# Loading the x tiles from two queues: four of the eight issued by ACT instead of SP

## The chip, the cores and the metric

The kernel runs on all 8 cores of one Trainium2 chip. Each core runs the same program on its own tokens, without talking to the others. The metric is the device time in microseconds of the slowest core. The engines of a core are called PE (TensorE), DVE (VectorE), ACT (ScalarE), POOL (GpSimd) and SP (SyncE). SP, ACT and POOL can each issue DMA transfers; all of them are carried out by the core's 16 DMA engines.

## The reference, cut to what matters

One inference step of a hybrid flow-matching block: a context of 128 tokens and 1024 latent tokens, width 1024, in float32. What the opening of the kernel computes is this:

```python
xs = x_sample + grid_pos_embed(rows, x_sample.dtype)[None]
mod = jax.nn.silu(c) @ w_ada + b_ada
shift1, scale1, gate1, shift2, scale2, gate2 = jnp.split(mod, 6, axis=-1)
h = rms_norm(x, norm_g[0]) * (1 + scale1) + shift1      # rms over the 1024 channels of a token
z = h @ w_in
# then: Fourier, pooling and mLSTM branches on z, gates, w_out, a second norm and a SwiGLU
```

## The kernel before, in words

**Tiling.** Seven cores take 148 latent tokens each as their own, the eighth takes the context. But every core loads all 1024 tokens of its group, since the mixers need them. x is held with channels on the partitions: eight tiles `x[:, k]` of 128 channels by 1024 tokens, 512 KB each, 4 KB in each partition (`KT` = 8).

**The opening.** For each k in order, VectorE adds the position table to tile k (L1173; `pos_g` for the first four tiles, `pos_w` for the last four). ScalarE squares the sum into `sq` (L868), a ring of four buffers, and copies the core's own columns to `x_own` (L869). TensorE multiplies the squares by a matrix of ones (L489, in `sum_squares`), two halves of 512 columns for each tile, and so sums the squares over all channels in two PSUM banks. Only when all eight tiles are summed does VectorE take the diagonal (L1186, L1188), ScalarE the root (L871), VectorE the inverse; TensorE spreads it over the partitions again (L573). Beside this the modulation vector `mod` is built from `w_ada` and Silu(c): in part by VectorE (`ada_step`, L1075 and L1078), in part by TensorE (`ada_direct`, L520). The first h tile (L847, ScalarE) needs both. `keep_up` (L499) multiplies matrices whose result nobody reads.

**The queues.** SP's program is nearly all DMA issues. It begins with `pos_g`, then x tiles 0 to 3, `pos_w`, x tiles 4 to 7, then the first blocks of `w_ada` into `ada_first` (L446, 1 MB each), then the stream of all weights through a ring of buffers (L474), where each issue may wait until the buffer's last user is done. POOL issues the small vectors (`vec`, which holds c, at L1417). ScalarE's program begins with the wait for `vec`, the Silu (L861) and a dummy Sqrt that loads that table (L836); then come the squares. ScalarE issues no DMA before its stores of `new_m`, `new_C` and `new_n` (L988, L1009, L1010), late in the kernel. Each x tile has its own semaphore `s_x[k]`.

**The rest**, from 57 us on, is a long row of matmuls fed by the weight stream; the change does not touch it.

Of the kernel before, what the change touches and what calls it, by code (L numbers as in the profile page):

```python
# [29 lines left out]
KT = D // P  # L30
# [108 lines left out]
def build(nc, xT, vectors, w_ada, w_stream, w_gate, w_pool, b_gate, m0, state_C, k_pos, k_base, k_valid, k_neg,  # L139
          k_mix, k_sel, k_both, k_mask, y_out, new_C, new_n, new_m):  # L140
    with ExitStack() as top:
        def sb(stack, name, shape, dt=F32):
            return stack.enter_context(nc.sbuf_tensor(name, shape, dt))

        def sem(name):
            return top.enter_context(nc.semaphore(name))
# [59 lines left out]
        x = sb(s, "x", [P, KT, T])  # L206
# [90 lines left out]
        s_x = [sem(f"x_landed{k}") for k in range(KT)]  # L297
# [40 lines left out]
        def landed(eng, unit):  # L338

            if unit not in AT:  # L340
                eng.wait_ge(s_ada_first[unit[1] // 2 if unit[1] < KT else unit[1] - KT // 2], 16)
                return
            slot, _, uses = RAW_RING[AT[unit]]
            eng.wait_ge(s_raw[slot], 16 * (uses + 1))

        def raw_of(unit):
            if unit not in AT:
                return ada_first[:, unit[1]]
            slot = RAW_RING[AT[unit]][0]
            for first, end, buf in ((0, RAW, raw), (RAW, RAW_KEYS, raw_keys), (RAW_KEYS, RAW_OWN, raw_own),  # L350
                                    (RAW_OWN, RAW_FFN, raw_ffn), (RAW_FFN, RAW_LATE, raw_late)):
                if first <= slot < end:
                    return buf[:, slot - first]
# [7 lines left out]
        def unit_done(eng, i):  # L361

            if i < Q0:
                eng.wait_ge(s_kmm, 2 * (i + 1))
            elif i in BOTH:
                eng.wait_ge(s_omm, ((i - FO0 + 1) * KT) // FT)
            else:
                eng.wait_ge(s_unit, i - Q0 + 1 - sum(b < i for b in BOTH))

        def consumed(eng, unit):  # L370

            kind, n = unit
            if kind == "ada":
                eng.wait_ge(s_ada, ADA_STEP[n])
            elif kind == "mov":
                eng.wait_ge(s_movlo, n + 1 + (n >= 2))
            elif kind == "const":
                if (n + 1) * BLOCKS <= POOL_BLOCKS:
                    eng.wait_ge(s_pl, 1)
                else:  # L380
                    eng.wait_ge(s_g1, 2)
            elif n < Q0:
                eng.wait_ge(s_lo, n + 1)
            else:
                unit_done(eng, n)
# [46 lines left out]

        @block.sync
        def _(sp):
            for k in range(KT):
                if k == 0:
                    sp.dma_start(pos_g[:], k_pos[:, 0:KT // 2 * POS_G]).then_inc(s_pos, 16)
                elif k == KT // 2:
                    sp.dma_start(pos_w[:], k_pos[:, KT // 2 * POS_G:]).then_inc(s_posw, 16)
                sp.dma_start(x[:, k], xT[:, k]).then_inc(s_x[k], 16)  # L440
            def ada_source(n):
                return w_ada[MOD_ORDER[n // KT] * KT + n % KT]

            first = w_ada[MOD_ORDER[0] * KT:(MOD_ORDER[0] + 1) * KT].rearrange("k p n -> p k n")
            for n in range(KT // 2):
                sp.dma_start(ada_first[:, 2 * n:2 * n + 2], first[:, 2 * n:2 * n + 2]).then_inc(s_ada_first[n], 16)  # L446
            for n, unit in enumerate(STREAM):
                if n == 2:
                    for b in range(KT, 2 * KT):
                        sp.dma_start(ada_first[:, b], ada_source(b)).then_inc(s_ada_first[b - KT // 2], 16)  # L450
                slot, had, _ = RAW_RING[n]
                if had is not None:
                    consumed(sp, STREAM[had])
                elif slot >= RAW_FFN:

                    unit_done(sp, FI0 - 1)
                elif slot >= RAW_OWN:

                    unit_done(sp, OU0 - 1)
                elif slot >= RAW_KEYS:  # L460

                    sp.wait_ge(s_vmm, NT)
                elif slot >= RAW:

                    unit_done(sp, Q0 - 1)
                if unit[0] == "ada":
                    src = ada_source(unit[1])
                elif unit[0] == "const":
                    src = k_mix[unit[1]]
                elif unit[0] == "mov":  # L470
                    src = w_stream[unit[1]]
                else:
                    src = w_stream[8 + unit[1]]
                sp.dma_start(raw_of(unit)[:, 0:src.shape[-1]], src).then_inc(s_raw[slot], 16)  # L474
            for half in range(2):
                sp.wait_ge(s_out, half + 1)
                sp.dma_start(y_out[:, 4 * half:4 * half + 4], y2[:, 4 * half:4 * half + 4]).then_inc(s_st, 16)
            sp.wait_ge(s_st, 32)
            sp.wait_ge(s_mst2, 32)
            sp.wait_ge(s_nst, 32)  # L480
# [346 lines left out]
        def _(act):  # L827
# [25 lines left out]
            def keys_out(i):  # L853

                for half in range(2):
                    act.wait_ge(s_kmm, 2 * i + half + 1)
                    act.activation(kT[:, i, half * HALF:(half + 1) * HALF], bank[6 + half], ACT.Copy,
                                   scale=float(DH) ** -0.5).then_inc(s_kev, 1)

            act.wait_ge(s_vec, 16)  # L860
            act.activation(silu_c[:], vec[:, V_C:V_C + KT], ACT.Silu).then_inc(s_silu, 1)  # L861
            act.wait_ge(s_set, 1)
# [765 lines left out]
```

## Time and profile before

| | us |
|---|---|
| median of the runs | 493.44 (493.09 to 493.79, 2 runs) |
| the profiled run | 492.66 |
| its span, first to last instruction, slowest core (7) | 490.6 |
| spans of the eight cores | 485.5 to 490.6 |
| TensorE busy | 466.8 |
| VectorE busy | 217.4 |
| ScalarE busy | 107.5 |

The profile is of one execution. The durations below come from it; a sum made of them is a change of 492.66 and is carried over to the median. A "releaser" is what ended an engine's wait. A DMA issue's duration is the time for which the issuing queue was occupied, not that of the transfer.

### The profile page before, as it was taken

To read this page: it belongs to the slowest core of one execution; us is meant where nothing else is said; L and a number is where in the kernel's file an instruction comes from. 1 tells how busy PE (TensorE), PEld (TensorE's weight loads), DVE (VectorE), ACT (ScalarE), POOL (GpSimd) and SP (SyncE) were. 2 spreads that over 40 slices of the span, in tenths; PEclk is the share of its full clock that TensorE was granted. 3 is DMA by queue.
4 is the path that set the end of the run, shared out by engine and by line. 5 is a ranking of instruction groups with operands and counts; after the bars stand their busy time and mean duration, and the time that the engine had idled before them with its cause. 6 is when DMAs were issued, how large, how long until landed. Compare 5 with 4: busy or idle time off the path is not lost.

```text
span 490.6 us, 7235 instructions; the slowest of 8 cores (485.5 to 490.6 us)
## 1 busy us (share of the span) xinstructions
PE 466.8 (95%) x2974; PEld 417.9 (85%) x2974; DVE 217.4 (44%) x418; ACT 107.5 (22%) x210; POOL 55.2 (11%) x42
## 2 busy tenths in 40 slices
PE   3979999999989999999999999999999999999992
PEld 1449699888867888879999989999899999999992
DVE  1589897539941517005333433564832222220214
ACT  3711387323111100022113013101231111110000
POOL 3000002000020000109866300000000000000000
PEclk8886699999978999999999999999999999999998
DMA  8999506767271998099445436737999999960001
GB/s 224 327 328 335 182 1 168 235 205 215 68 251 48 308 332 298 21 272 360 140 135 160 168 120 189 254 103 247 293 330 334 308 337 333 372 220 1 1 1 49
DMA packets 29264, 101.50 MB, mean 207 GB/s; under 512 B 3392, under 2 KB 4560, under 8 KB 29232
## 3 DMA queue, kind: packets, MB, share of 16 engines
q1 hardware_dynamic: 27296, 98.51, 61.8%
q0 software_dynamic: 736, 2.01, 1.6%
q10 hardware_dynamic: 1200, 0.53, 0.4%
q8 instruction: 24, 0.39, 0.3%
q14 instruction: 8, 0.07, 0.1%
HBM read 99.90 MB, written 1.13 MB: 206 GB/s over the span
## 4 chain that ended last, share of the span: by engine, by line
PE 83%; DVE 9%; DMA 4%; ACT 2%; issue 1%; POOL 0%; DVEq 0%; POOLq 0%
PE bank L805 18%; PE bank L563 17%; PE bank L817 9%; PE bank L394 5%; PE bank L395 5%; PE bank L396 5%; PE bank L775 3%; PE bank L684 3%; PE bank L489 3%; DVE acc L1078 2%; PE bank L633 2%; PE bank L507 2%; PE bank L520 2%; DMA vec<-in_vectors 2%; PE bank L677 2%; DMA raw<-in_w_ada 2%
## 5 line engine op out<-in xcount | busy, mean ns | idle before, releaser
L394 PE MATMUL bank<-wm_hi,h 128*128 128x272 f32 (+2 forms) x136 | 47.3, 348 | 1.2 <-ACT h L847 1.2
L395 PE MATMUL bank<-wm_lo,h 128*128 128x272 f32 (+2 forms) x136 | 46.9, 345 | 0.0
L396 PE MATMUL bank<-wm_hi,h 128*128 128x272 f32 (+2 forms) x136 | 46.8, 344 | 0.0
L1078 DVE SCALAR_TENSOR_TENSOR acc<-raw,silu_c,acc 128x1024 f32<-128x1024 f32 x23 | 29.5, 1284 | 19.9 <-DMA raw<-in_w_ada 18.4
L1386 DVE TENSOR_TENSOR ab<-bank,rstd 128x149 f32<-128x149 f32 x44 | 13.5, 313 | 54.8 <-PE bank L805 54.8
L563 PE MATMUL bank<-h_own,raw_keys 128*128 128x148 f32 x240 | 31.5, 289 | 0.0
L563 PEld LDWEIGHTS bank<-h_own,raw_keys 128*128 128x128 f32 x240 | 30.7, 190 | 0.0
L394 PEld LDWEIGHTS bank<-wm_hi,h 128*128 128x128 f32 x136 | 26.6, 195 | 4.1 <-issue 1.3
L396 PEld LDWEIGHTS bank<-wm_hi,h 128*128 128x128 f32 x136 | 26.6, 195 | 2.7
L395 PEld LDWEIGHTS bank<-wm_lo,h 128*128 128x128 f32 x136 | 26.6, 196 | 2.7
L563 PE MATMUL bank<-h_own,raw 128*128 128x148 f32 x208 | 28.2, 291 | 0.0
L563 PEld LDWEIGHTS bank<-h_own,raw 128*128 128x128 f32 x208 | 26.8, 190 | 1.7 <-issue 1.6
L805 PE MATMUL bank<-h,raw_ffn 128*128 128x149 f32 x192 | 25.8, 292 | 1.2 <-DVE h L1369 1.0
L805 PEld LDWEIGHTS bank<-h,raw_ffn 128*128 128x128 f32 x192 | 24.8, 189 | 2.2 <-issue 1.3
L394 PE MATMUL bank<-h,w_hi 128*128 128x512 f32 x64 | 25.4, 396 | 0.0
L395 PE MATMUL bank<-h,w_hi 128*128 128x512 f32 x64 | 25.3, 395 | 0.0
L396 PE MATMUL bank<-h,w_lo 128*128 128x512 f32 x64 | 25.3, 395 | 0.0
L1018 ACT ACTIVATE silu_a<-ab 128x148 f32<-128x148 f32 x22 | 9.2, 418 | 67.6 <-DVE ab L1386 67.6
L805 PE MATMUL bank<-h,raw_keys 128*128 128x149 f32 x176 | 23.1, 289 | 0.0
L805 PEld LDWEIGHTS bank<-h,raw_keys 128*128 128x128 f32 x176 | 22.7, 189 | 0.0
L489 PE MATMUL bank<-sq,ones 128*128 128x512 f32 x32 | 15.5, 647 | 6.1 <-ACT sq L868 6.1
L805 PE MATMUL bank<-h,raw 128*128 128x149 f32 x160 | 20.7, 289 | 0.0
(251 smaller groups left out, 813.3 us busy)
## 6 DMA issues: line engine op xcount, KB each, us to landing
raw<-in_w_stream SPq DMA_DIRECT2D x45, 512.0 KB, 11.5
raw_keys<-in_w_stream SPq DMA_DIRECT2D x39, 512.0 KB, 6.0
raw<-in_w_ada SPq DMA_DIRECT2D x26, 512.0 KB, 7.2
raw_ffn<-in_w_stream SPq DMA_DIRECT2D x18, 512.0 KB, 12.7
raw_own<-in_w_stream SPq DMA_DIRECT2D x12, 512.0 KB, 6.8
raw_late<-in_w_stream SPq DMA_DIRECT2D x12, 512.0 KB, 9.1
x<-in_xT SPq DMA_DIRECT2D x8, 512.0 KB, 12.6
ada_first<-in_w_ada SPq DMA_DIRECT2D x4, 1024.0 KB, 21.1
```

Of the source, the lines that this page charges most:

```text
L394: pe.matmul(out, a_hi, b_hi, start=start, stop=False)
L395: pe.matmul(out, a_hi, b_lo, start=False, stop=False)
L396: return pe.matmul(out, a_lo, b_hi, start=False, stop=stop)
L489: m = pe.matmul(bank[half], ones, sq[:, k % 4, half * HALF:(half + 1) * HALF], start=k == 0, stop=k == KT - 1)
L507: m = pe.matmul(mod_bank(j)[:, k:k + 1], acc_of(j)[:, ktile(k)], ones[:, 0:1], start=j >= 2, stop=j >= 2)
L563: m = pe.matmul(local_bank(i)[:, 0:OWN], weight(i, k), rhs[:, k], start=k == 0, stop=k == KT - 1)
L684: m = pe.matmul(bank[n][:, 0:2 * OWN], v[:, j, n * DH:(n + 1) * DH], prob[:, j % 2, 2 * n:2 * n + 2].rearrange("p d t -> p (d t)"), start= ...
L775: m = pe.matmul(bank[3 * (n % 2) + b][:, 0:OWN], weight(i, k), src, start=k == tiles[0], stop=k == tiles[-1])
L805: m = pe.matmul(local_bank(i)[:, 0:OWN + 1], weight(i, k), h2[:, k], start=k == 0, stop=k == KT - 1)
L817: m = pe.matmul(bank[n % 2][:, 0:OWN], weight(i, g % KT), f[:, j], start=j == 0, stop=j == FT - 1)
L1078: dve.scalar_tensor_tensor(to, raw_of(("ada", n)), silu_c[:, k:k + 1], to, ALU.mult, ALU.add).then_inc(s_ada, 1)
L1386: dve.tensor_tensor(ab[:, j % 2, is_b], local_bank(i)[:, 0:OWN + 1], rstd2[:, 1], ALU.mult).then_inc(s_fev, 1)
```

## The change

SP's first loop takes only the even tiles, with the two position tables at their places between them. ScalarE issues the four odd tiles, before it waits for `vec`. The semaphores and everything behind them stay as they are.

```diff
         @block.sync
         def _(sp):
-            for k in range(KT):
+            for k in range(0, KT, 2):
                 if k == 0:
                     sp.dma_start(pos_g[:], k_pos[:, 0:KT // 2 * POS_G]).then_inc(s_pos, 16)
                 elif k == KT // 2:
...
+            for k in range(1, KT, 2):
+                act.dma_start(x[:, k], xT[:, k]).then_inc(s_x[k], 16)
             act.wait_ge(s_vec, 16)
             act.activation(silu_c[:], vec[:, V_C:V_C + KT], ACT.Silu).then_inc(s_silu, 1)
```

## Rows read from the trace of the kernel before

**Rows 1.** The page: TensorE's total; 40 slices of 12.3 us, DMA share and rate.
```profile
PE 466.8 (95%) x2974; PEld 417.9 (85%) x2974; DVE 217.4 (44%) x418; ACT 107.5 (22%) x210; POOL 55.2 (11%) x42
...
DMA  8999506767271998099445436737999999960001
GB/s 224 327 328 335 182 1 168 235 205 215 68 251 48 308 332 298 21 272 360 140 135 160 168 120 189 254 103 247 293 330 334 308 337 333 372 220 1 1 1 49
```

**Rows 2.** The chain that ended last, core 7: start us, us, what.
```profile
1.36 8.14 DMA vec<-in_vectors
9.53 0.21 ACT silu_c L861
9.76 1.28 ACT L836
...
12.25 15.55 PE bank L489 x32
...
32.99 3.39 PE bank L573 x4
...
57.45 0.99 ACT h L847 x3
...
130.57 7.46 DMA raw<-in_w_ada
```

**Rows 3.** Timeline, VectorE: start us, us, engine line op, forms, [idle before <-releaser].
```profile
8.20 1.23 DVE L1173 TENSOR_TENSOR x<-x,pos_g 128x1024 f32<-128x1024 f32 x1 [8.20 <-DMA x<-in_xT]
10.84 1.23 DVE L1173 TENSOR_TENSOR x<-x,pos_g 128x1024 f32<-128x1024 f32 x1 [1.41 <-DMA x<-in_xT]
12.66 1.22 DVE L1173 TENSOR_TENSOR x<-x,pos_g 128x1024 f32<-128x1024 f32 x1 [0.60 <-DMA x<-in_xT]
...
17.33 2.47 DVE L1173 TENSOR_TENSOR x<-x,pos_w 128x1024 f32<-128x1024 f32 x2 [1.41 <-DMA x<-in_xT]
...
20.91 2.50 DVE L1173 TENSOR_TENSOR x<-x,pos_w 128x1024 f32<-128x1024 f32 x2 [1.11 <-DMA x<-in_xT]
...
25.41 0.75 DVE L1075 TENSOR_SCALAR acc<-ada_first,silu_c 128x1024 f32<-128x1024 f32 x1 [1.99 <-DMA ada_first<-in_w_ada]
```

**Rows 4.** Timeline, ScalarE: the Silu, the squares of tiles 0 and 4.
```profile
9.53 0.21 ACT L861 ACTIVATE silu_c<-vec 128x8 f32<-128x8 f32 x1 [7.50 <-DMA vec<-in_vectors]
...
11.16 1.04 ACT L868 ACTIVATE sq<-x 128x1024 f32<-128x1024 f32 x1
...
18.59 1.06 ACT L868 ACTIVATE sq<-x 128x1024 f32<-128x1024 f32 x1 [1.36 <-DVE x L1173]
```

**Rows 5.** Timeline, SP's queue: the opening's issues.
```profile
0.76 0.38 SPq L437 DMA_DIRECT2D pos_g<-in_k_pos  x1
1.20 2.12 SPq L440 DMA_DIRECT2D x<-in_xT  x4
3.37 0.56 SPq L439 DMA_DIRECT2D pos_w<-in_k_pos  x1
3.97 2.67 SPq L440 DMA_DIRECT2D x<-in_xT  x4
6.68 7.83 SPq L446 DMA_DIRECT2D ada_first<-in_w_ada  x4
```

**Rows 6.** Two stretches of L489 alone: busy us, then clock, DMA share, GB/s.
```profile
12.25:15.65 3.40, 3.40 (x5) 1.55 (x6) 0.54 1.01 286
15.65:27.80 12.15, 12.13 (x29) 5.09 (x27) 1.00 1.00 346
```

**Rows 7.** DMA queues in 360 to 364 us; the new_C store's issue and landing.
```profile
q1 hardware_dynamic: 322, 1.16, 89.1%
q10 hardware_dynamic: 320, 0.16, 13.5%
...
352.14 0.63 ACTq L1009 DMA_DIRECT2D out_new_C<-prob  x1
...
DMA to landing us min/median/max: 19.5/19.5/19.5
```

**Rows 8.** Queues in 1.5 to 2 us; new_m's issue, 303 to 304; 356.5 to 357.
```profile
q1 hardware_dynamic: 3, 0.01, 18.1%
...
300.52 0.52 ACTq L988 DMA_DIRECT2D out_new_m<-R  x1
...
q10 hardware_dynamic: 10, 0.00, 0.6%
...
q10 hardware_dynamic: 3, 0.00, 1.0%
```

**Rows 9.** Timeline of core 0: the spreading of the inverse root, the first h.
```profile
32.21 3.78 PE L573 MATMUL bank<-diag,ones 128*128 128x512 f32 x4 [1.88 <-DVE diag L1193]
...
59.80 2.45 ACT L847 ACTIVATE h<-x,mod 128x128 fp32r<-128x128 f32 x8 [21.09 <-DVE mod L1050]
```

## The prediction

> **What bounds the kernel now.** I read the page first. TensorE is busy for 95% of the span, and the line of DMA digits is at 8 to 9 tenths in the first four slices of 12.3 us, then falls to 0 in the sixth [rows 1]. So a change in how the first transfers are issued can act only in the opening, up to about 50 us, and what it does there is read from the chain of waits of that stretch. That chain [rows 2] runs: `vec` lands at 9.5 us, ScalarE applies Silu and loads the Sqrt table, squares the first x tile, and then TensorE runs 32 matmul records of L489 (the column sums of squares of the eight x tiles) back to back, 12.25 to 27.80. From there the chain goes over the inverse root and its spreading (L573) and the modulation to the first h tile at 57.45. No x transfer is on the chain. The question is how far each one is from it.
>
> The slack of x0. VectorE adds the position table to x0 at 8.20, which is when x0 lands, and takes 1.23 us [rows 3]. ScalarE squares it only at 11.16, after the table load [rows 4]. x0 could therefore land at 11.16 - 1.23 - 0.03 = 9.9: 1.7 us later, for nothing.
>
> The slack of x4. L489's first 3.40 us run at a granted clock of 0.54, which is the 1.2 GHz level, and the rest at 1.00, 2.4 GHz [rows 6]. The first of eight tiles takes the 3.4 us; the other seven take (15.55 - 3.4)/7 = 1.73 us each. Tile 4 would start at 12.25 + 3.4 + 3 x 1.73 = 20.8. Its square is ready at 18.59 + 1.06 = 19.65 [rows 4]. So x4, added at 17.33 [rows 3], may be 1.2 us later.
>
> **What is removed and saved.** SP no longer issues four x transfers. Four x and two more issues fill 1.20 to 6.68 with `pos_w` [rows 5], so `ada_first` is issued about 2.3 us earlier. That gives nothing: the 16 DMA engines are 8 to 9 tenths busy from the first slice on [rows 1], `ada_first` lies behind all the x bytes in either kernel, and those bytes are the same.
>
> **What is added on ScalarE.** Four DMA issues of about 0.63 us (its own issue of a 512 KB transfer [rows 7]), 2.5 us in all. They stand ahead of the Silu, and behind them on ScalarE's queue are the Silu, the Sqrt table and the squares. The cover is ScalarE's wait for `vec`, 7.50 us idle up to 9.53 [rows 4]. Cost 0; without that cover it would be 2.5.
>
> **What is moved: the order of arrival.** This is where the cost is. Before, there is one queue and x arrives in order. After, there are two: SP's holds pos_g, x0, x2, pos_w, x4, x6, `ada_first`; ACT's holds x1, x3, x5, x7. The kernel has one stretch in which both hardware queues move data, the store of new_C at 352 us. In 360 to 364 us q1 (SP) moved 322 packets and q10 (ACT) 320 [rows 7]: the engines take one packet from each in turn. There the ACT packets were small; here pos_g and x have the same 4 KB rows, so equal packets are equal bytes, and each queue gets half.
>
> In units of one 512 KB transfer (pos_w is 0.25), before: x0 has landed after 2 units (8.20), x1 after 3 (10.84), x2 after 4 (12.66), x4 after 6.25 (17.33), x6 after 8.25 (20.91), x7 after 9.25 (by 22.16, the second addition of that row) [rows 3]. That is (20.91 - 8.20)/6.25 = 2.03 us a unit. The bandwidth is taken as unchanged. After, by turns: x0 is SP's second unit, so ACT has moved two as well: 4 units, 12.7 us instead of 8.2. x2: 6 units, 17.33 - 0.25 x 2.03 = 16.8. x4: all four of ACT's (the eight small packets of pos_w pass beside eight large ones) and 4.25 of SP's, 8.25 units: 20.9 instead of 17.3. x6: 22.2 instead of 20.9. The odd tiles come earlier (x1 after 2 units, x7 after 7.8), which is worth nothing, as VectorE, ScalarE and TensorE all take the tiles in order.
>
> How far x0 is late depends on when ACT's queue begins to move. Both ends from rows: SP's first packets are seen in 1.5 to 2 us, about 1.1 us after its first issue at 0.76; ACT's store of new_m, issued at 300.52, has its first packets in 303 to 304, about 3 us after [rows 8]. If ACT is as quick as SP, x0 is at 12.7. If it is 1.9 us slower, SP moves about 0.9 unit alone, x0 needs 0.9 + 2 x 1.1 = 3.1 units: 11.0. I take 12.3, nearer the first, because at 0.75 us no backlog stands ahead of ACT's issue, as one did at 300.
>
> **The sum.** By x0: addition 1.23, hand-over 0.03, square to matmul 1.09 (11.16 to 12.25): TensorE starts at 12.3 + 2.35 = 14.65, 2.4 later. Bounds: 11.0 gives +1.1, 12.7 gives +2.8. By x4, independently: 20.91 + 1.23 + 0.03 + 1.06 + 0.05 = 23.3 for tile 4, then 4 x 1.73 = 6.9: the end of L489 at 30.2 instead of 27.8, +2.4. If ACT is 1.9 us late, the x4 figure stays (SP then needs 4.1 more turns, which still pass all four of ACT's), so +1.1 is not the floor: x4 holds it at +2.4. Were ACT 3 us later than SP (1.5 units alone), x4 comes at 7.75 units, 19.9, and the loss is 1.4. So 1.4 to 2.8, and I take 2.4.
>
> Does something later give it back? VectorE's first two `ada` steps need data that land at 25.4 [rows 3] and would end near 28, still before 30.2, so they hide. After L489 the chain is VectorE and TensorE work with no DMA wait up to 57.45 [rows 2]; it moves as a block. The DMA wait of 7.46 us on the chain at 130.57 [rows 2] is for a ring slot that VectorE itself had freed, and the queue had run dry at 61 to 74 us [rows 1], so that transfer moves with its consumer. Nothing absorbs the 2.4.
>
> The profiled run took 492.66 us, its span 490.6; the median of the runs is 493.44, 0.8 above it. Profiled: 492.66 + 2.4 = 495.1. For the median: 493.44 + 2.4 = **495.8 us**, +0.5%. About 2% (9.9 us) is what a measurement of this kernel can tell from no change, so this is within it.
>
> The Trainium skill (DMA: Bandwidth & Descriptors, Issuing engines are not separate DMA queues) says that transfers started from several engines run on the same 16 DMA engines and interleave, and that only the sequencer's issue time is saved. By that alone the sum would be 0, 493.4 us, the first rival's time; the trace agrees on the interleaving (322 packets to 320).
>
> **Rivals.**
> - *Hidden anyway*, 493.4 us: ACT's queue starts so late that x keeps its order. Deciding point: x4 must land by 18.4 (20.8 - 2.4), that is 7 units with only 2.75 of ACT's among them, so ACT would have to begin some 4.5 us after SP. For it: ACT's first packets of new_C were seen 4.4 us after their issue [rows 7, 8]. Against: SP's queue was then full, at 0.8 us it is empty.
> - *TensorE's clock*, 498.9 us, slower: a later start meets the clock differently. On core 7 the time from the start of L573 to the first h is 57.45 - 32.99 = 24.5 us; on core 0, whose clock stayed at the 1.2 GHz level, it is 59.80 - 32.21 = 27.6 [rows 2, 9]. Price 3.1 on top of 2.4. It decides if the slowest core is one of those. Against: the cores' spans lie within 5 us and core 0 is not the slowest.
> - *Odd tiles held up behind a full SP queue*, 502.3 us, slower: new_C on ACT took 19.5 us to land [rows 7]. If x1 (issued at 0.8) took that, it lands at 20.3, and tile 1 starts at 20.3 + 2.35 = 22.7; with seven tiles at 1.73 and half a cold start more (1.7) L489 ends at 36.5, +8.7. It decides from x1 landing past 15.65 - 2.35 = 13.3. Against: before, SP issued its first 9.25 units (4.85 MB) by 6.68 without being held up [rows 5], and ACT's four issues are over by 3.3.
> - *Two queues feed the engines better*, 492.4 us, faster: in the first slice they moved 224 GB/s against 327 in the second [rows 1]. At 327 four units (2.1 MB) from 2 us on are there at 8.4, x0 costs nothing and `vec` comes perhaps 1 us sooner. Gain 1. Against: the engines' busy share is 8 to 9 tenths in that slice too, so it is not the feeding that lacks.
>
> **How the numbers follow.** Order of arrival 0.62 (own range 494.8 to 496.3), hidden 0.13, clock 0.12, held up 0.08, better fed 0.05. The range takes in all but the held-up case: 492.6 to 499.0. Over 2% slower takes more than 503.3, the tail of the held-up case, 0.03; over 2% faster 0.01; within 2% 0.96.
>
> **What would show it.** In the changed trace: x0 added at about 12.3 and x4 at about 20.9 instead of 8.20 and 17.33; the idle time before the second and fourth addition gone, since the odd tile is there; L489 beginning near 14.7 and ending near 30.2; the Silu still near 9.5 to 10.5, waiting for `vec` and not for the issues; q10 moving as many packets as q1 until about 19 us; the first h near 59.9 on core 7. I am wrong if x0 still lands before 9.9 (hidden), if L489 pauses between tiles for more than 1 us (held up), or if the first h is late by more than L489's end is (clock).

## The result, and the profile after

| us | before | after |
|---|---|---|
| median of all runs | 493.82 (21 runs) | 496.58 (23 runs) |
| the profiled run | 492.66 | 495.6 |
| its span, slowest core | 490.6 (core 7) | 493.6 (core 5) |
| mean of the eight cores' spans | 488.7 | 490.7 |

Some runs of either kernel were longer, with a lower granted TensorE clock on some cores, and the ratio leaves them out; in the experiments below every run has such cores, those of the kernel before too, and like is compared with like. The ratio after to before is 1.0047, with a 95% interval of 1.0033 to 1.0062: 2.3 us slower (1.6 to 3.1), from 493.8 to 496.1. The forecast was 495.8, 2.4 slower, and within 2%.

The page of the kernel after, slowest core 5; the lines answer to [rows 1].
```profile
span 493.6 us, 7235 instructions; the slowest of 8 cores (487.1 to 493.6 us)
PE 466.1 (94%) x2974; PEld 416.8 (84%) x2974; DVE 215.7 (44%) x418; ACT 107.2 (22%) x210; POOL 55.2 (11%) x42
...
DMA  8999502964282899089445436826999999960001
GB/s 219 314 322 336 196 2 31 346 198 132 111 282 79 254 328 354 22 260 334 151 144 171 149 113 199 260 79 269 305 311 336 311 325 336 368 224 1 1 1 49
```
TensorE does the same work in the same time (466.1 against 466.8, each on its slowest core) and the span is longer: the added time is waiting. The rate in the first four slices is what it was (219, 314, 322, 336 against 224, 327, 328, 335). The second queue brings no more bytes.

The timeline of core 7 after, the opening: start us, us, engine line operation, [idle before <-releaser]. It answers to [rows 2 to 5].
```profile
0.75 2.59 ACTq L861 DMA_DIRECT2D x<-in_xT  x4
...
1.18 0.89 SPq L440 DMA_DIRECT2D x<-in_xT  x2
...
11.17 0.21 ACT L863 ACTIVATE silu_c<-vec 128x8 f32<-128x8 f32 x1 [6.52 <-DMA vec<-in_vectors]
...
13.69 2.36 DVE L1175 TENSOR_TENSOR x<-x,pos_g 128x1024 f32<-128x1024 f32 x2 [13.69 <-DMA x<-in_xT]
...
14.95 1.06 ACT L870 ACTIVATE sq<-x 128x1024 f32<-128x1024 f32 x1 [2.05 <-DVE x L1175]
...
16.06 16.35 PE L489 MATMUL bank<-sq,ones 128*128 128x512 f32 x32 [9.09 <-ACT sq L870]
...
17.03 2.36 DVE L1175 TENSOR_TENSOR x<-x,pos_g 128x1024 f32<-128x1024 f32 x2 [0.98 <-DMA x<-in_xT]
...
21.60 4.63 DVE L1175 TENSOR_TENSOR x<-x,pos_w 128x1024 f32<-128x1024 f32 x4 [2.21 <-DMA x<-in_xT]
...
37.61 3.78 PE L573 MATMUL bank<-diag,ones 128*128 128x512 f32 x4 [3.30 <-DVE diag L1195]
...
62.11 4.20 ACT L847 ACTIVATE h<-x,mod 128x128 fp32r<-128x128 f32 x14 [18.01 <-DVE mod L1052]
```
Before, the additions came one by one, at the pace of the landings [rows 3]. Now they come in groups (x2, x2, x4): the odd tile is always there already when its even neighbour lands. x0 lands at 13.69 instead of 8.20 and x4 at 21.60 instead of 17.33. The first square waits for the addition (2.05 us), not for the table load behind the Silu as in [rows 4]. That is the moved cause: the releaser of TensorE's chain is no longer `vec` but x0.

The chain that ended last, core 5 after, begins like this (start us, us, what); before it began with `vec` [rows 2].
```profile
1.18 12.97 DMA x<-in_xT
...
15.44 1.07 ACT sq L870
16.55 16.44 PE bank L489 x32
```

DMA queues of core 7 after, 4 to 16 us: packets, MB, busy share of the 16 engines.
```profile
q10 hardware_dynamic: 453, 1.65, 48.8%
q1 hardware_dynamic: 480, 1.55, 42.5%
q0 software_dynamic: 96, 0.18, 6.3%
```
Half and half, as the 322 packets to 320 of [rows 7] said, here in bytes too. The third queue, q0, is POOL's with the small vectors. On this core SP's first packets are in 2 to 2.5 us and ScalarE's in 2.5 to 3, so the second queue started about 0.5 us behind the first.

The delay followed through the kernel, as means over the eight cores of the profiled runs (us):

| | before | after | later by |
|---|---|---|---|
| Silu (`vec` there) | 8.85 | 10.42 | 1.6 |
| x0 added | 7.91 | 12.22 | 4.3 |
| x4 added | 16.54 | 20.17 | 3.6 |
| L489 starts | 11.57 | 14.59 | 3.0 |
| L489 ends | 27.62 | 31.05 | 3.4 |
| first h | 58.23 | 60.94 | 2.7 |
| keys, first matmul | 91.41 | 94.25 | 2.8 |
| first `h_own` matmul | 205.1 | 207.1 | 2.0 |
| span | 488.7 | 490.7 | 2.0 |

The whole loss is there by 31 us, at 3.4 us, and 1.4 of it is given back by 207 us; then it stays. These are one run of each kernel. In the changed kernel the mean of the eight spans went from 489.8 to 492.8 over 19 runs, so the last row is less certain than the marks of the opening.

The mean also hides how much the cores differ. x0 is added at 10.5 to 11.0 on cores 1, 2, 4 and 6 and at 13.5 to 14.2 on cores 0, 3, 5 and 7 (before, 6.9 to 8.8 on all). By 10.4 us the DMA engines of the first group had moved 2.4 MB, those of the second 2.0 to 2.1. Why they differ is open.

### The profile page after: what moved, and what is told of

Same layout as the page of the kernel before. It is cut to its first block, busy times and chain, and to the rows that moved or that the text cites. A ratio compares the mean times of both kernels' runs of the same rounds, so it can differ in the third digit from the quotient of the medians.

```text
span 493.6 us, 7235 instructions; the slowest of 8 cores (487.1 to 493.6 us)
## 1 busy us (share of the span) xinstructions
PE 466.1 (94%) x2974; PEld 416.8 (84%) x2974; DVE 215.7 (44%) x418; ACT 107.2 (22%) x210; POOL 55.2 (11%) x42
## 4 chain that ended last, share of the span: by engine, by line
PE 82%; DVE 10%; DMA 4%; ACT 2%; issue 1%; SPq 0%; DVEq 0%
PE bank L805 18%; PE bank L563 17%; PE bank L817 9%; PE bank L394 5%; PE bank L395 5%; PE bank L396 5%; DVE acc L1080 3%; PE bank L489 3%; PE bank L775 3%; PE bank L684 3%; DMA x<-in_xT 3%; PE bank L520 2%; PE bank L633 2%; PE bank L507 2%; PE bank L677 2%; DMA raw<-in_w_stream 1%
## 5 line engine op out<-in xcount | busy, mean ns | idle before, releaser
L1388 DVE TENSOR_TENSOR ab<-bank,rstd 128x149 f32<-128x149 f32 x44 | 13.5, 313 | 54.8 <-PE bank L805 54.8
L489 PE MATMUL bank<-sq,ones 128*128 128x512 f32 x32 | 16.4, 678 | 10.8 <-ACT sq L870 10.8
L489 PEld LDWEIGHTS bank<-sq,ones 128*128 128x128 f32 x32 | 6.9, 220 | 20.3 <-ACT sq L870 11.9
```

The costliest lines, as they stand in the source:

```text
L489: m = pe.matmul(bank[half], ones, sq[:, k % 4, half * HALF:(half + 1) * HALF], start=k == 0, stop=k == KT - 1)
L1388: dve.tensor_tensor(ab[:, j % 2, is_b], local_bank(i)[:, 0:OWN + 1], rstd2[:, 1], ALU.mult).then_inc(s_fev, 1)
```

## The experiments

Two theories stood against each other. *Order*: the loss is that x0 and x4 arrive behind bytes that nobody needs yet, and it must come from one queue too if the order is the same. *Second queue*: the loss is made by ScalarE's issues, by `vec` being late, or by what two hardware queues do to each other. Each median is compared with that of the kernel before, run beside it on the same chip, and the marks of the opening with c_before. Up to the end of L489 a mark repeats to some 0.3 us in the mean of eight cores when a kernel is run again on one chip (e1_order, e2_tables); the first h repeats only to 0.8. The argument rests on the marks up to L489, which are surer than the medians. Brackets after a difference are 95% intervals.

| mean over 8 cores, us | x0 added | Silu | L489 start | L489 end | first h | median of runs, less before's |
|---|---|---|---|---|---|---|
| c_before | 8.55 | 9.37 | 12.10 | 28.53 | 58.56 | |
| c_after | 12.93 | 10.70 | 15.29 | 31.43 | 61.16 | +1.6 (-1.9 to 5.0) |
| e1_order | 13.34 | 9.05 | 15.70 | 31.91 | 61.63 | +5.5 (0.3 to 11.9) |
| e1_order_again | 13.53 | 8.95 | 15.89 | 32.20 | 62.20 | +5.0 (1.0 to 29) |
| e7_one | 11.27 | 10.03 | 13.66 | 30.16 | 60.15 | -1.7 (-3.4 to 0.7) |
| e3_last | 12.94 | 11.21 | 15.30 | 32.87 | 63.78 | +5.9 (1.0 to 8.9) |
| e4_behind | 7.51 | 8.36 | 15.49 | 37.17 | 69.94 | +10.5 (5.7 to 13.4) |
| e2_tables | 8.71 | 10.35 | 13.07 | 29.13 | 58.97 | +3.8 (-2.0 to 5.3) |
| e2_tables_again | 8.78 | 10.31 | 13.03 | 29.37 | 59.78 | +1.2 (-2.7 to 3.1) |
| e5_vec | 9.09 | 5.91 | 11.46 | 27.64 | 58.53 | -1.4 (-5.0 to 1.5) |
| e5_vec_again | 8.75 | 5.84 | 11.12 | 27.10 | 57.24 | -1.3 (-22 to 1.0) |
| e6_vec_split | 7.00 | 3.61 | 9.36 | 27.16 | 59.58 | +0.2 (-3.8 to 3.0) |

**The two kernels again, c_before and c_after**, without an edit of their own.

> The kernel before, unchanged, for its trace beside those of the experiments on their chip. Every theory: time of before, 522.8 on the chip of the earlier experiments, and the opening as in the first trace: x0 added near 7.9, L489 from 11.6 to 27.6 on the mean over the cores.

> The changed kernel on the same chip. Theory (order): x0 near 12.2 to 13.5, L489 from about 15 to 32, and a loss of 2.5 to 5 us as with the order alone from one queue, which lost 5.0 and 5.5. Rival (the second queue softens or worsens it): a loss under 1 us or over 7.

On this chip the kernel before opens 0.5 to 0.9 later than in the result's trace (x0, L489). Against it, L489 of the changed kernel starts 3.2 and ends 2.9 later, where the result had 3.0 and 3.4. The mean of the eight spans is 2.5 longer (0.7 to 3.2), at the lower end of the 2.5 to 5 expected; the median, +1.6, has an interval that takes in no change.

**e1_order: the order alone.** The kernel before; SP issues everything, in the order in which two queues taking turns would deliver it. ScalarE issues nothing.
```diff
-            for k in range(KT):
-                if k == 0:
+            for what in ("g", 1, 3, 0, 5, 2, 7, "w", 4, 6):
+                if what == "g":
```

> SP alone issues everything, in the order in which the units land in the changed kernel: pos_g, x1, x3, x0, x5, x2, x7, pos_w, x4, x6. ScalarE issues nothing. Theory (the order of arrival costs): x0 is again the fourth unit and x4 lands after 8.25, so x0 is added near 12.2 and x4 near 20.2 as in the changed kernel, L489 ends about 3 us later than before, time 496 to 497. Rival (the second queue or ScalarE's issues ahead of the Silu cost): time of before, 493.8.

Timeline of e1_order, core 7.
```profile
1.20 5.58 SPq L441 DMA_DIRECT2D x<-in_xT  x6
...
9.68 0.21 ACT L862 ACTIVATE silu_c<-vec 128x8 f32<-128x8 f32 x1 [7.64 <-DMA vec<-in_vectors]
...
14.05 2.36 DVE L1174 TENSOR_TENSOR x<-x,pos_g 128x1024 f32<-128x1024 f32 x2 [14.05 <-DMA x<-in_xT]
...
16.41 15.59 PE L490 MATMUL bank<-sq,ones 128*128 128x512 f32 x32 [9.87 <-ACT sq L869]
...
20.70 4.63 DVE L1174 TENSOR_TENSOR x<-x,pos_w 128x1024 f32<-128x1024 f32 x4 [0.75 <-DMA x<-in_xT]
```
It is the picture of the kernel after (additions x2 and x4, x0 at 14.05, L489 from 16.41) with one hardware queue, with `vec` as early as before (9.05 in the mean against 9.37), and with no issue on ScalarE. L489 starts 3.6 and ends 3.4 later, in e1_order_again 3.8 and 3.7. The order alone makes the whole loss at L489; neither the second queue nor ScalarE's issues are needed for it. This is the run that settles it for the opening. The medians, +5.5 and +5.0, lie above the 2 to 4 expected and above c_after's +1.6, but their intervals overlap.

**e7_one: a smaller dose.** The kernel before; only x7, the last tile, goes to ScalarE.
```diff
-                sp.dma_start(x[:, k], xT[:, k]).then_inc(s_x[k], 16)
+                if k < KT - 1:
+                    sp.dma_start(x[:, k], xT[:, k]).then_inc(s_x[k], 16)
...
+            act.dma_start(x[:, KT - 1], xT[:, KT - 1]).then_inc(s_x[KT - 1], 16)
```

> The kernel before with only the last tile, x7, issued by ScalarE. By turns x7 is among the first two units, and every unit of SP's comes one unit (2.0 us) later: x0 after 3 units, near 9.9, x4 near 18.6. Theory (order, priced by slack): of the 2.0 us the 1.3 to 1.7 of slack ahead of the first square hide most, L489 starts and ends 0.5 to 1 us later, time 0.5 to 1 us over before. Rival (a fixed cost of a second queue with x data): the loss of c_after.

x0 is added 2.7 later (2.0 expected), with one unit more ahead of it and not two, and L489 starts and ends 1.6 later. That is more than the 0.5 to 1 expected: x0's slack in c_before is 12.10 - 8.55 - 2.37 = 1.2, and 2.7 - 1.2 leaves 1.5. One tile costs half of what four do. In the spans (+0.2 in the mean, -1.3 to 1.6) and the median it can't be seen.

**e3_last: the wrong half.** x0 to x3 on SP, x4 to x7 on ScalarE.
```diff
+            for k in range(KT // 2):
                 sp.dma_start(x[:, k], xT[:, k]).then_inc(s_x[k], 16)
...
+            for k in range(KT // 2, KT):
+                act.dma_start(x[:, k], xT[:, k]).then_inc(s_x[k], 16)
```

> ScalarE issues x4 to x7, SP pos_g, x0 to x3 and pos_w. The same bytes and the same share on each queue as in the changed kernel, a worse order: by turns x0 lands after 4 units (12.7), x1 after 6 (16.8), x2 after 8 (20.4), x3 after 9 (22.4). Theory (order, priced by slack): tile 3 is the one that binds, its square is ready at 22.4 + 2.35 = 24.8, five tiles of 1.73 follow, L489 ends near 33.4 against 27.8, time 5 to 6 us over before, 499 to 500, twice the loss of the change. Rival (a fixed cost of the second queue or of four issues on ScalarE): the loss of the change again, 496.6.

Timeline of e3_last, core 7.
```profile
11.12 1.23 DVE L1173 TENSOR_TENSOR x<-x,pos_g 128x1024 f32<-128x1024 f32 x1 [11.12 <-DMA x<-in_xT]
...
13.49 5.92 PE L487 MATMUL bank<-sq,ones 128*128 128x512 f32 x8 [7.77 <-ACT sq L868]
...
18.64 1.23 DVE L1173 TENSOR_TENSOR x<-x,pos_g 128x1024 f32<-128x1024 f32 x1 [3.19 <-DMA x<-in_xT]
...
21.00 1.98 PE L487 MATMUL bank<-sq,ones 128*128 128x512 f32 x4 [1.60 <-ACT sq L868]
```
Each of x0 to x3 now has an unneeded tile beside it, so on this core TensorE is stopped between tiles (1.60 us ahead of tile 2) as well as at its start; five of the eight cores have such a stop. L489 ends 4.3 later, where 5.6 was expected and c_after has 2.9. The mean span is 5.8 longer (2.8 to 7.0), which meets the 5 to 6 expected in part through the clock: on two cores L573 to h took 27.5 us, on none in c_before. So the order is worse and costs more, with the same bytes on each queue, though not the double that was expected at L489.

**e2_tables: two queues, x in order.** The position tables on ScalarE, all of x on SP.
```diff
-                if k == 0:
-                    sp.dma_start(pos_g[:], k_pos[:, 0:KT // 2 * POS_G]).then_inc(s_pos, 16)
...
+            act.dma_start(pos_g[:], k_pos[:, 0:KT // 2 * POS_G]).then_inc(s_pos, 16)
+            act.dma_start(pos_w[:], k_pos[:, KT // 2 * POS_G:]).then_inc(s_posw, 16)
```

> ScalarE issues the two position tables ahead of its wait for vec, SP all eight x tiles in order. Both queues are used, but the first addition still needs two units (pos_g and x0, which now share the engines) and every later tile has the same units ahead of it. Theory (order): x0 added within 0.5 us of 7.9 on the mean over the cores, time within 0.5 us of before, 493.8. Rival (two queues or issues on ScalarE cost by themselves): 1 to 3 us slower, L489 starts later although x0 does not.

Timeline of e2_tables, core 7.
```profile
9.30 1.23 DVE L1171 TENSOR_TENSOR x<-x,pos_g 128x1024 f32<-128x1024 f32 x1 [9.30 <-DMA pos_g<-in_k_pos]
...
10.32 0.21 ACT L859 ACTIVATE silu_c<-vec 128x8 f32<-128x8 f32 x1 [7.35 <-DMA vec<-in_vectors]
...
13.04 15.79 PE L485 MATMUL bank<-sq,ones 128*128 128x512 f32 x32 [6.28 <-ACT sq L866]
```
x0 and pos_g together land when they did (mean 8.7 against 8.55), as the order theory has it. But L489 starts 1.0 and ends 0.6 later (0.9 and 0.8 in e2_tables_again), and "no loss" missed at these marks. What is late is `vec`: the Silu is at 10.35 instead of 9.37, and the squares come 1.63 behind it. So a second hardware queue does have a price of its own, about 1 us at L489's start, through POOL's small transfer. The medians, +3.8 and +1.2, can't show it: both intervals take in no change. In the kernel after it hides behind x0.

**e4_behind: the four issues without cover.** The kernel after, with ScalarE's issues moved behind the Silu.
```diff
-            for k in range(1, KT, 2):
-                act.dma_start(x[:, k], xT[:, k]).then_inc(s_x[k], 16)
             act.wait_ge(s_vec, 16)
             act.activation(silu_c[:], vec[:, V_C:V_C + KT], ACT.Silu).then_inc(s_silu, 1)
+            for k in range(1, KT, 2):
+                act.dma_start(x[:, k], xT[:, k]).then_inc(s_x[k], 16)
```

> The changed kernel with ScalarE's four issues moved behind the Silu. x0 and vec are alone at the start, so x0 lands as before (7.9). But the Sqrt table and the squares now stand behind four issues of 0.5 to 0.6 us: the cover of the issues is gone. Theory: the issues cost about 2.2 us on the path, the first square starts near 12.7 on the mean over the cores instead of 10.5; the odd tiles start to move only at about 9.8 and share with SP, so x3, x5 and x7 come late as well and may stall TensorE by 1 to 2 us more. Time 2 to 4 us over before, 496 to 498. Rival (issues on ScalarE are free wherever they stand): the loss is only that of late odd tiles, L489 starts as before at 11.6.

Timeline of e4_behind, core 7.
```profile
8.06 1.22 DVE L1175 TENSOR_TENSOR x<-x,pos_g 128x1024 f32<-128x1024 f32 x1 [8.06 <-DMA x<-in_xT]
...
8.55 4.92 ACTq L863 DMA_DIRECT2D x<-in_xT  x4
...
14.91 1.04 ACT L870 ACTIVATE sq<-x 128x1024 f32<-128x1024 f32 x1
...
20.35 2.36 DVE L1175 TENSOR_TENSOR x<-x,pos_g 128x1024 f32<-128x1024 f32 x2 [11.06 <-DMA x<-in_xT]
...
22.71 15.25 PE L489 MATMUL bank<-sq,ones 128*128 128x512 f32 x28 [2.93 <-ACT sq L870]
```
Of ScalarE's line of issues in the same kernel and core, the time from issue to landing.
```profile
DMA to landing us min/median/max: 11.8/15.0/18.8
```
The queues of the same core in 10 to 12 us (packets, MB, share): only SP's and POOL's.
```profile
q1 hardware_dynamic: 124, 0.47, 97.6%
q0 software_dynamic: 12, 0.03, 6.0%
```
The expectation, a time 2 to 4 us over before, missed by far: L489 ends 8.6 later and the median is 10.5 higher. Three things were not in it. The four issues took 4.92 us here, not 2.59, and the first square came 6.0 after the Silu (14.40 against 8.36 in the mean) instead of 1.63, so uncovered issues cost 4.4. On core 7 ScalarE's queue moved nothing before 13 us, though its first issue was at 8.55: x1 landed 11.8 us after it. And the first h is 11.4 later, not 8.6, since on all eight cores the stretch from L573 to h took 27.5 to 27.6 us, at a lower granted clock; c_before's took 24.5 to 25.7. That stretch on core 7, first here, then in c_before (us, busy us of PE, PEld, DVE, ACT, POOL, then clock, DMA share, GB/s):
```profile
43.17:70.76 27.59, 27.35 (x112) 22.13 (x112) 21.35 (x42) 3.29 (x6) 0.00 (x0) 0.56 0.50 168
32.78:57.40 24.62, 24.38 (x112) 19.12 (x112) 21.25 (x42) 3.29 (x6) 0.00 (x0) 0.64 0.92 310
```
Late odd tiles are what the "held up" rival spoke of. That its 8.7 is near the 8.6 measured is chance: it put a landing 19.5 us behind an issue at 0.8, and here it was 11.8 behind one at 8.55. In the kernel after, the issues are at 0.75, when SP's queue is empty, and ScalarE's first packets come about 2 us later instead of over 4. That it is the full SP queue that slows the issues and holds the packets back is inferred from this difference; no run changes it alone.

**e5_vec: the other releaser.** The kernel before; `vec` is issued by ScalarE, first of all, instead of by POOL.
```diff
+            act.dma_start(vec[:], vectors).then_inc(s_vec, 16)
             act.wait_ge(s_vec, 16)
...
-            pool.dma_start(vec[:], vectors).then_inc(s_vec, 16)
```

> The kernel before with one edit: vec is issued by ScalarE at its very beginning instead of by POOL. If vec binds the start of L489 before (and x0 has slack), vec lands in the first 5 us, the Silu and both tables are over by 8, the first square starts when x0 is added, 7.9 + 1.3 = 9.2 instead of 10.5, and L489 begins and ends 1.3 us earlier: time 492.5 where before is 493.8. Rival (the start is bound by x0 anyway): no change.

Timeline of e5_vec, core 7.
```profile
5.13 0.21 ACT L862 ACTIVATE silu_c<-vec 128x8 f32<-128x8 f32 x1 [2.64 <-DMA vec<-in_vectors]
...
8.42 1.23 DVE L1174 TENSOR_TENSOR x<-x,pos_g 128x1024 f32<-128x1024 f32 x1 [8.42 <-DMA x<-in_xT]
...
10.79 15.48 PE L489 MATMUL bank<-sq,ones 128*128 128x512 f32 x32 [3.82 <-ACT sq L869]
```
`vec` is 3.5 us earlier, and x0 becomes the releaser at once, half a microsecond later than before; L489 starts 0.6 and ends 0.9 earlier, where 1.3 was expected. In e5_vec_again, on another chip, the marks are the same to some 0.5 us, except the first h. The first h of e5_vec is not earlier than c_before's at all (58.53 against 58.56): on two of its cores L573 to h took 27.6 us. The median is 1.4 and 1.3 lower, each time with an interval that takes in no change. So `vec` and not x0 held the start before. Of x0's slack, 1.2 in the mean of c_before, 0.5 went to its own delay and 0.6 was gained. It is the best version found, but a gain is not shown.

**e6_vec_split: x0 earlier too.** As e5_vec, and only the quarter of pos_g that tile 0 needs ahead of x0, the rest behind it.
```diff
-                    sp.dma_start(pos_g[:], k_pos[:, 0:KT // 2 * POS_G]).then_inc(s_pos, 16)
+                    sp.dma_start(pos_g[:, 0], k_pos[:, 0:POS_G]).then_inc(s_pos, 16)
+                elif k == 1:
+                    sp.dma_start(pos_g[:, 1:], k_pos[:, POS_G:KT // 2 * POS_G]).then_inc(s_pos_rest, 16)
```

> As the run with vec on ScalarE, and pos_g in two transfers: the quarter that x0 needs (128 KB) ahead of x0, the other three behind it. x0 then is complete after 1.25 units instead of 2, 1.5 us earlier: added near 6.4. Theory: L489 starts near 8.8 and then meets tile 4, whose square is not ready before 18.9, so of 2.8 us about 1.9 is kept at its end: 491.9. Rival: the units after x0 come in smaller rows and later, nothing is kept beyond the 1.3 of vec.

Timeline of e6_vec_split, core 3.
```profile
5.87 1.22 DVE L1177 TENSOR_TENSOR x<-x,pos_g 128x1024 f32<-128x1024 f32 x1 [5.87 <-DMA x<-in_xT]
...
8.24 3.30 PE L492 MATMUL bank<-sq,ones 128*128 128x512 f32 x4 [2.02 <-ACT sq L872]
...
13.56 3.70 PE L492 MATMUL bank<-sq,ones 128*128 128x512 f32 x8 [2.02 <-ACT sq L872]
...
26.03 0.75 DVE L1079 TENSOR_SCALAR acc<-ada_first,silu_c 128x1024 f32<-128x1024 f32 x1 [2.49 <-DMA ada_first<-in_w_ada]
...
28.09 1.22 DVE L1190 TENSOR_TENSOR diag<-bank,base 128x1024 f32<-128x1024 f32 x1
```
L489 starts 2.7 earlier than in the kernel before and ends 1.4 earlier, where 1.9 was expected, and on this core it pauses 2.02 for x1, not for tile 4. VectorE then takes the diagonal 0.5 earlier only (28.09 against 28.63 in the mean), since it first does the `ada` step whose data land at 26.0. An earlier start meets the next wait for bytes. The first h is even 1.0 later (59.58 against 58.56), and that is for the most part the clock: three cores took 27.5 to 27.6 us from L573 to h, where none did in c_before.

## Why the prediction held, and where it did not

**The bound of the opening and the slack of x0** held. e5_vec, in which `vec` is early, starts L489 at x0 + 2.37, and the kernel after does the same (13.69 to 16.06); e2_tables starts it at the Silu + 2.7. The slack of x4 was never put to the test: in the kernel after L489 is one piece of 32 matmuls on all eight cores, so no core waited for x4. The floor of +2.4 that the working drew from x4 is not shown; the loss came through x0 alone.

**"Cost 0" for the four issues** held, for the reason given: on core 7 they are over by 3.34 and ScalarE then waits 6.52 us for `vec`. The price without cover, 2.5, was too small: in e4_behind it was 4.4.

**The order of arrival** held in kind. Queues take equal turns (453 packets to 480), and e1_order makes the loss from one queue. By size: x0 at 12.3 was forecast, and the mean over the cores is 12.22; on core 7, for which it was written, it is 13.69, past the bound of 12.7, and of the eight cores only core 1 (11.03) lies between the bounds of 11.0 and 12.7. The mean fits because four cores lie above and three below, which is luck. x4 at 20.9: mean 20.17, core 7 21.60. The Trainium skill (DMA: Bandwidth & Descriptors, Issuing engines are not separate DMA queues) says that transfers issued from several engines share the same 16 DMA engines, interleaved, and that what one saves is issue time. The trace agrees on the sharing; the time by that alone, 493.4, is not what came: the interleaving itself changed which bytes were there first, and that cost 0.47%.

**Later by "+2.4" at L489's start and end** was too small. On the mean the start is 3.0 and the end 3.4 later, on core 7 3.8 and 4.6. Two terms make it up on core 7: x0 1.4 later than forecast (13.69 against 12.3), and L489's own length, which is 16.35 and not 15.55 (1.4 + 0.8, with 2.4 forecast, is the 4.6). The clock of its second part shows why, core 7 after, the two stretches of L489 (busy us, then clock, DMA share, GB/s):
```profile
16.00:19.50 3.50, 3.44 (x4) 1.51 (x5) 0.50 0.93 206
19.50:32.40 12.90, 12.90 (x29) 5.42 (x27) 0.95 0.99 351
```
The first part is at the 1.2 GHz level as before; the second at 0.95 on the mean where it was 1.00 [rows 6]. The working took 1.00 for granted. Core 7 had one of the shortest L489 before; over the eight cores it took 15.4 to 17.0 before and 15.9 to 16.9 after, so the mean grew by 0.4 only.

**"The Silu still near 9.5 to 10.5"** missed: 11.17 on core 7, 1.6 later on the mean. No term stood for a second hardware queue's effect on POOL's `vec`. It cost nothing here, since x0 is later still; e2_tables shows its price, 1 us, when x0 is not.

**"Nothing absorbs the 2.4"** failed in the profiled pair. Of 3.4 us on the mean, 0.7 is gone at the first h: before, core 0 took 27.6 from L573 to h [rows 9] and core 3 the same (31.48 to 59.08), after, all eight take 24.4 to 25.7. Whether the change made that or chance did is open; between c_before and c_after only 0.3 is gone there, and neither has a core at 27.6. And some 0.8 more is gone where TensorE meets VectorE's `ada` steps at L507: from the keys to the first `h_own` matmul it takes 113.7 before and 112.9 after, and on core 7 116.6 and 111.4. There one sees it: core 7, 140 to 155 us, busy us of PE, PEld, DVE, ACT, POOL, then clock, DMA share, GB/s; before:
```profile
140.00:145.00 5.00, 4.22 (x28) 4.08 (x30) 1.12 (x3) 1.25 (x2) 0.29 (x1) 0.67 0.87 262
145.00:150.00 5.00, 5.00 (x22) 3.27 (x19) 1.75 (x1) 0.42 (x1) 2.39 (x1) 0.50 0.36 129
150.00:155.00 5.00, 5.00 (x18) 3.67 (x17) 1.28 (x1) 0.42 (x1) 0.00 (x0) 0.81 0.00 0
```
after:
```profile
140.00:145.00 5.00, 5.00 (x29) 4.19 (x28) 3.39 (x3) 0.98 (x2) 0.00 (x0) 1.00 0.96 261
145.00:150.00 5.00, 4.99 (x34) 3.69 (x34) 1.15 (x3) 1.74 (x3) 2.69 (x1) 0.71 0.81 283
150.00:155.00 5.00, 5.00 (x20) 3.76 (x19) 1.29 (x1) 0.42 (x1) 0.00 (x0) 0.95 0.13 48
```
and the wait that stands in the first of them, from the waits of TensorE before (us in total, times, longest); after, core 7 has none there:
```profile
PE bank L507 <- DVE acc L1078: 1.9, 1, 1.9
```
The kernel before ran into this wait and lost the clock (0.67, 0.50, 0.81); after, TensorE came 4.7 us later and VectorE's step was done. So core 7, the slowest before, ended at 490.4 with an opening 4.7 us longer, and core 5 became the slowest. That TensorE's lateness removes the wait is read from this one pair of traces and was not tried by an experiment. After, cores 0, 1, 3 and 5 wait there for 0.5 to 0.7, where before cores 2, 3 and 7 waited for 0.8 to 1.9; so it is partly a matter of which core meets it.

So the total came out near the forecast (+2.3 against +2.4) by luck in part. In the profiled pair two misses offset: the opening lost 1.0 more than forecast, and 1.4 was given back. And the forecast followed core 7, whose own span did not grow at all, while the time is that of whichever core is slowest.

**The rivals.** *Hidden* and *better fed* fall: x0 is added at 12.2 on the mean, past 9.9, and the rate of the first slice is 219 against 224. *Held up* falls for this kernel (L489 is one piece of 32 matmuls); late odd tiles are real in e4_behind. *Clock*: its extra 3.1 between L573 and h did not come; the other way round, two cores of the kernel before had it and none after. But it is a real price of this kernel: e4_behind paid it on all eight cores, e3_last on two, and e6_vec_split, which starts earlier, on three. Neither a later nor an earlier start alone decides it. A slip in the ranges: 492.6 to 499.0 was said to take in all but the held-up case, and leaves out the better-fed one, at 492.4.

## What to carry to other kernels

A second DMA queue took its half from the first here as soon as it had work (453 packets to 480). Before moving transfers to another engine's queue, write down the order in which their bytes are consumed, count the units that arrive ahead of the first one needed with turns taken, and compare with its slack; transfers in order in one queue that the DMA engines can hardly keep up with are best left there. Be wary too of issues on a compute engine that stand behind its first wait: in e4_behind, with the other queue full by then, the four issues themselves took 4.92 us instead of 2.59, and the first tile landed 11.8 us after its issue.

## What the runs showed of the hardware that was not expected

- A small transfer of POOL's gets later the more ScalarE's queue moves beside SP's: the Silu that waits for it ran at 9.0 to 9.4 (mean; c_before, e1_order) with SP's queue alone, at 10.0 to 10.4 with one or two transfers of ScalarE's beside it (e7_one, e2_tables), and at 10.7 to 11.2 with four (c_after, e3_last). In the result's pair of traces it is 8.85 and 10.42. The same `vec`, issued by ScalarE at 0.75, was used at 5.9 and 5.8, and made x0 later by 0.5 in the first of the two.
- ScalarE's four issues took 2.59 us at 0.75 and 4.92 us at 8.55, with SP's queue full; on core 7 the first packets of the latter were seen after 13 us.
